# One burst of index sums per segment of 512 keys in an eight-core encoder block

**Trace summary.** How to read it: one execution, slowest core, us unless ns; L and a number is a source line. 1 busy time by engine, 2 the same in 40 slices (tenths; PEclk the granted TensorE clock), 3 DMA queues, 4 the chain that set the end, 5 groups by cost and what they waited for, 6 DMA issues and landing times.

```text
span 2819.6 us, 53229 instructions; the slowest of 8 cores (2812.5 to 2819.6 us)
## 1 busy us (share of the span) xinstructions
PE 2722.9 (97%) x18402; PEld 1411.9 (50%) x18402; DVE 1395.5 (49%) x2560; ACT 1122.7 (40%) x1992; POOL 165.3 (6%) x141
## 2 busy tenths in 40 slices
PE   3999999999999999999999999999999999999998
PEld 2554333333333458888888444444444444444443
DVE  3671476886886968888877223240121012112106
ACT  4771578777776137777788000030000000000002
POOL 1111000000000000000000000000000100000000
PEclk9999999999999999999999999999999999999999
DMA  8568176666566863433233999996837558582782
GB/s 202 186 174 151 34 113 104 118 117 117 118 102 120 155 151 55 84 75 65 44 85 40 187 168 167 144 138 82 105 46 78 72 75 105 60 98 41 83 109 120
DMA packets 345584, 301.89 MB, mean 107 GB/s; under 512 B 92912, under 2 KB 310000, under 8 KB 338032
## 3 DMA queue, kind: packets, MB, share of 16 engines
q0 software_dynamic: 215264, 147.43, 43.0%
q1 hardware_dynamic: 130064, 151.06, 19.6%
HBM read 383.49 MB, written 50.33 MB: 154 GB/s over the span
## 4 chain that ended last, share of the span: by engine, by line
PE 91%; DVE 3%; DMA 2%; issue 2%; ACT 2%; SPq 0%; DVEq 0%; POOL 0%; ACTq 0%; POOLq 0%
PE ps L106 51%; PE ps L612 15%; PE ps L722 5%; PE ps L708 4%; PE ps L563 4%; PE ps L690 4%; PE ps L609 2%; PE ps L626 2%; PE ps L644 2%; PE ps L540 1%; DVE arena L1087 1%; DMA arena<-w_in 1%; ACT arena L924 0%; ACT arena L956 0%; DMA arena<-arena 0%
## 5 line engine op out<-in xcount | busy, mean ns | idle before, releaser
L106 PE MATMUL ps<-arena 128*128 128x512 bf16 (+1 forms) x8256 | 1498.3, 339 | 10.2 <-DVE arena L1267 4.5
L106 PEld LDWEIGHTS ps<-arena 128*128 128x128 bf16 x8256 | 732.2, 98 | 745.3 <-issue 16.0
L612 PE MATMUL ps<-arena 128*128 128x512 bf16 x2048 | 462.4, 380 | 1.3 <-ACT arena L902 1.2
L1087 DVE TENSOR_SCALAR_CACHE_REDUCE arena<-arena 128x512 bf16<-128x512 f32 (+7 forms) x160 | 418.0, 2613 | 53.1 <-DMA arena<-arena 34.3
L924 ACT ACTIVATE arena<-ps,arena 128x512 bf16<-128x512 f32 x576 | 361.4, 692 | 147.5 <-PE ps L626 121.9
L956 ACT ACTIVATE arena<-ps 128x512 bf16<-128x512 f32 x576 | 338.5, 598 | 101.6 <-PE ps L708 73.4
L977 ACT ACTIVATE arena<-ps 128x512 f32<-128x512 f32 x88 | 52.5, 597 | 795.5 <-PE ps L106 795.5
L1267 DVE TENSOR_TENSOR arena<-ps,arena 128x512 bf16<-128x512 f32 x88 | 60.9, 692 | 540.7 <-PE ps L106 540.7
L612 PEld LDWEIGHTS ps<-arena 128*128 128x128 bf16 x2048 | 190.6, 98 | 245.4 <-issue 33.1
L1199 DVE TENSOR_TENSOR arena<-arena 128x512 bf16<-128x512 bf16 x576 | 233.1, 419 | 63.4 <-ACT arena L956 42.8
L722 PE MATMUL ps<-arena 128*128 128x129 bf16 x2304 | 229.6, 221 | 11.4 <-DVE arena L1199 9.6
(11 more groups left out here) (133 smaller groups left out, 1514.9 us busy)
## 6 DMA issues: line engine op xcount, KB each, us to landing
arena<-w_in POOLq DMA_DIRECT2D x22, 2048.0 KB, 23.2
arena<-x_all SPq DMA_DIRECT2D x38, 1024.0 KB, 5.7
arena<-w_ff_gate POOLq DMA_DIRECT2D x22, 1024.0 KB, 15.8
arena<-w_ff_up POOLq DMA_DIRECT2D x22, 1024.0 KB, 20.3
arena<-w_ff_down POOLq DMA_DIRECT2D x12, 1536.0 KB, 22.3
g_s<-arena SPq DMA_DIRECT2D x64, 256.0 KB, 4.3
arena<-g_s SPq DMA_DIRECT2D x64, 256.0 KB, 9.4
v_s<-arena SPq DMA_DIRECT2D x32, 256.0 KB, 3.1
```

The source lines that it names most:

```text
L106: last = pe.matmul(out, lhsT=lhsT(kc), rhs=rhs(kc), start=kc == 0, stop=kc == n - 1)
L612: mm = pe.matmul(ps[6 + u % 2][:, :], lhsT=WF[u // 8 % 2][:, kc, c * 128:(c + 1) * 128], rhs=xnT[:, kc, th * 512:(th + 1) * 512], start=kc ...
L1087: dve.tensor_scalar(out=Mtm[:, 0:nk], in0=sc[:, 0:nk], scalar1=mid[:, c], scalar2=0.0, op0=ALU.is_gt, op1=ALU.add, accum_out=cnt[:, cc]).t ...
```

**Starting point.**

| what | before |
|---|---|
| median of 3 runs | 2821.55 us (2818.54 to 2822.85) |
| profiled execution, time | 2820.66 us |
| its span, slowest core | 2819.6 us (cores 2812.5 to 2819.6) |
| TensorE matmul busy | 2722.9 us, 97% |
| ScalarE busy | 1122.7 us, 40% |
| VectorE busy | 1395.5 us, 49% |
| logits L626 x576, busy | 93.4 us |
| fill L612 x2048, busy | 462.4 us |
| fill L609 x512, busy | 122.4 us |
| ReLUs L924 x576 on ScalarE, busy | 361.4 us, idle before them 147.5 us |

**Task.**

```python
# per layer: h += (g_a*(y_a@w_oa) + g_b*(y_b@w_ob)) @ w_out ; then SwiGLU FFN ; final RMSNorm
proj = rms_norm(h, norm1_g) @ w_in            # z_a, q, c_kv, q_idx, k_idx, w_idx, gates
# indexer, per block of 128 queries, 16 index heads of width 64
logits = einsum("bthd,bsd->bths", qib, k_idx).astype(float32) * IDX_DIM ** -0.5
score = einsum("bth,bths->bts", wib.astype(float32) * IDX_HEADS ** -0.5, relu(logits))
score = where(adm[None], score, -inf)
_, sel = top_k(score, 256)                     # then latent attention over the chosen keys
```

**Modification.** The sums of a segment's 16 items are issued in one burst behind its last portion of fill (and behind the next segment's first four logits), in place of four groups of four. The ReLU results then need 16 buffers, where there were 8. The portions of fill ahead of the four groups of logits are 9, 15, 15 and 16 matmuls, where they were 13 or 14 each; their sum per segment stays. Each strip of the score bank still accumulates four items. ScalarE's waits for a free buffer reach 16 items back.

```diff
--- before.py
+++ after.py
@@ -156,7 +156,7 @@
     bounce = [V(112 * KB + s * 2 * KB, [512], F32) for s in range(4)]
     bounceb = [V(112 * KB + s * 2 * KB, [512], BF16) for s in range(4)]
     MT = V(120 * KB, [144, 128], BF16)
-    Rs = [V(88 * KB + s * KB, [512], BF16) for s in range(8)]
+    Rs = [V(a * KB, [512], BF16) for a in (88, 89, 90, 91, 92, 93, 94, 95, 157, 158, 159, 164, 165, 166, 167, 168)]
     sqv = V(156 * KB, [512], BF16)
     admb = V(160 * KB, [512], F32)
     Sm = [V(162 * KB + s * KB, [16, 32], BF16) for s in range(2)]
@@ -318,7 +318,7 @@
 
     def fill_mms(N):
 
-        return (N + 1) * NU_SC * 16 // NI
+        return (N + 1) * NU_SC * 16 // NI - (5, 3, 2, 0)[N // 4 % 4]
 
     MASK_AT = {fill_mms(items_before(i + 2) - 1) // 16: i for i in range(7)}
 
@@ -630,19 +630,21 @@
             ni = 16 * (i + 1)
             logits_four(i, 0)
             pe.wait_ge(v_dm, i + 1)
-            for n in range(0, ni, 4):
-                fill(fill_mms(items_before(i) + n + 3))
-                if n + 4 < ni:
-                    logits_four(i, n + 4)
-                sg = n // 16
-                seg = segs_before(i) + sg
-                if n % 16 == 0 and seg >= 2:
+            for n in range(0, ni, 16):
+                for m in range(4, 16, 4):
+                    fill(fill_mms(items_before(i) + n + m - 1))
+                    logits_four(i, n + m)
+                fill(fill_mms(items_before(i) + n + 15))
+                if n + 16 < ni:
+                    logits_four(i, n + 16)
+                seg = segs_before(i) + n // 16
+                if seg >= 2:
                     pe.wait_ge(a_sc, seg - 1)
-                for k in range(4):
+                for k in range(16):
                     N = items_before(i) + n + k
                     pe.wait_ge(a_R, N + 1)
-                    pe.matmul(ps[4 + seg % 2][32 * k:32 * k + 32, :], lhsT=Sm[i % 2][:, item(n + k)[2], :], rhs=Rs[N % 8],
-                              start=n % 16 == 0, stop=n % 16 == 12).then_inc(p_S, 1)
+                    pe.matmul(ps[4 + seg % 2][32 * (k % 4):32 * (k % 4) + 32, :], lhsT=Sm[i % 2][:, item(n + k)[2], :], rhs=Rs[N % 16],
+                              start=k < 4, stop=k >= 12).then_inc(p_S, 1)
 
         for i in range(8):
             scores(i)
@@ -919,9 +921,9 @@
                 sg, h = n // 16, n % 16
                 N = items_before(i) + n
                 act.wait_ge(p_L, N + 1)
-                if N >= 8:
-                    act.wait_ge(p_S, N - 7)
-                act.activation(out=Rs[N % 8], in_=ps[N % 4][:, :], func=AF.Relu, scale=absw[i % 2][:, item(n)[2]:item(n)[2] + 1]).then_inc(a_R, 1)
+                if N >= 16:
+                    act.wait_ge(p_S, N - 15)
+                act.activation(out=Rs[N % 16], in_=ps[N % 4][:, :], func=AF.Relu, scale=absw[i % 2][:, item(n)[2]:item(n)[2] + 1]).then_inc(a_R, 1)
                 if sg and h == 3:
                     score_copy(i, sg - 1)
                 if h % 4 == 0 and N:
```

**Predicted.** TensorE was taken to bound the stage from about 309 to 899 us. Saving 0.34 us less a 0.2 us stall in 26 segments gives 4 us, 9 if the stall hides; taking 6 gives 2815.5 us, range 2808 to 2823.

**Effect.** The kernel needs nearly the same time, 0.49% more.

The changed kernel takes 2835.29 us (median of 5 runs; before 2820.42 us beside it). The ratio to the kernel before is 1.0049 with a 95% interval of [1.0033, 1.0065]: slower by half a per cent. One of the five runs, at 3069.88 us, was in a slower state of one half of the chip and is left out of the ratio.

A forecast was written before the change was run, and what follows sets the result against it.

The forecast's parts named there:

- TensorE sets the pace and the stage's time reaches the end: From about 309 to 899 us TensorE hardly waits for ScalarE, so time saved on TensorE should shorten the whole kernel.
- a burst of 16 costs 0.98 us, so 0.34 us are saved in each of the later segments: Index sums on TensorE: one burst takes 0.98 us instead of 1.32; over all 36 segments 12 us at most.
- the wait of the four logits behind the portion of 9: After the burst and 9 fill matmuls, the eighth logit waits 0.2 us for ReLUs; some 26 segments lose 5 us.
- a term put at nothing: Fill on TensorE waiting for evictions of its units: the prediction names no such wait and counts no time for it.
- no change in the first ten segments: There an eviction has a second ScalarE operation of 0.63 us, ScalarE sets the pace, and no gain is counted.
- The way to the other side that was named: Strips' weight loads not hidden in the burst: each wave still costs 0.33 us, 7 us more, 2829 us; slower 0.12.

**Why the prediction was wrong.**

It forecast 2815.5 us with a range up to 2823, and the kernel takes 2835.29 (ratio 1.0049). The measured loss has two causes, and each alone is enough for nearly all of it. First, in the burst of 16 sums TensorE's sequencer passes a semaphore wait and a matmul each 126 ns, and it comes to them only behind the segment's last ReLU, so on the slowest core 22 of the 36 bursts take 1.44 us or more and not 0.98. Second, the portions of 9, 15, 15 and 16 fill matmuls give ScalarE too little time behind the burst and let fill run into PSUM banks not yet evicted. With one wait a burst and portions of 13 or 14 the kernel is faster than before (0.9973). With either cause put back it is slower: 1.0042 with the sixteen waits, 1.0045 with the uneven portions, 1.0049 with both. They overlap: a slow burst delays TensorE, so it waits less for the ReLUs, and a last portion of 16 gives the sequencer more lead, so the burst is less slow.

The account below splits the stage of scores and fill by what TensorE was at, from its matmuls' start times. The later 26 of the 36 segments are looked at apart from the first ten, beside which evicting a unit of fill takes a second ScalarE operation.

- **Right: TensorE sets the pace and the stage's time reaches the end.** The stage grew by 12.9 us and the kernel by 14.9 between medians.
- **Wrong, the largest step: a burst of 16 costs 0.98 us, so 0.34 us are saved in each of the later segments.** The figure is what the array needs, and with a single wait a burst all 36 took 0.98 us. In the changed kernel the sums of the later 26 segments took 35.0 us, where 25.5 were reckoned and 35.4 were spent before: next to nothing was saved there. The 0.33 us that four sums took before was read as the array's price alone. There four sums are few enough to be lined up during the fill in front, which hides the sequencer's 126 ns for each; sixteen behind four logits are not. Where the fourth logit ahead had waited for its ReLU, in the kernel before with the uneven portions, four sums took 0.62 us as well.
- **Mis-sized, and near by luck: the wait of the four logits behind the portion of 9.** The forecast was 0.2 us for each of 26 segments, 5 us; these logits took 18.5 us in them, where 14.0 were spent before, so 4.5. It was that small only because the slow burst gave ScalarE time. With the burst at the 0.98 us that the forecast reckoned with, the same logits took 24.0 us, 10 us more than before and twice the forecast. With 18 ReLU buffers in place of 16 that fell to 17.5 us, so most of it is the late start of the ReLUs.
- **Missed, a term put at nothing: fill waits longer for evictions.** Fill took 9.3 us more over the stage with the same matmuls, and 8.9 of them stand in front of the first matmul of a unit, which needs a bank whose eviction stands behind the group's first ReLU. The prediction counted the portions only as time between logits; it didn't ask where in a portion a unit ends. About half comes from the portions: put alone into the kernel before they raise these waits from 6.2 to 10.5 us, as a portion about as long as a unit meets the same place twice running. The other half comes from the burst: with it and portions of 13 or 14 they are 10.7 us. The four sums that stood between logits and fill are gone, and a unit that ends three matmuls into a portion waits 0.50 us where it waited 0.17.
- **Wrong: no change in the first ten segments.** They took 183.5 us in place of 180.9. The sums did gain 4.8 us there, but logits lost 4.4 and fill 3.1.
- **The way to the other side that was named** was that weight loads are not hidden in the burst, 0.33 us for every four sums, and 2829 us. The outcome was on that side, by another mechanism: the same weight loads are in the burst with one wait, and it takes 0.98 us. What made it long was the sixteen waits.

A step that would have caught half of it: the portions are an edit of their own. Put alone into the kernel before, they cost 1.01%, with 23.6 of the stage's 27.8 us more in the logits behind the portion of 9. In that kernel ScalarE needs 2.91 us from the start of a group's first ReLU to the end of its fourth, and the first starts only 0.54 us behind the group's first logit, so the last ends 3.45 us behind it. The fourth of the next logits needs its bank, and TensorE reaches those logits after 0.54 us of logits, 0.33 of sums and 9 x 0.216 + 0.1 = 2.0 of fill, 2.9 us together.

What stays open: no run moved the evictions ahead of a group's first ReLU, so that fill's waits end with such a step is argued from the traces and not shown. With one wait and portions of 13 or 14 they are still 11.2 us, and another 3.5 us are lost where a block's last burst follows fill directly and its single wait holds all sixteen sums for the last ReLU.

**What to carry to other kernels.**

Gathering small matmuls into one burst saves changes of shape only if the sequencer can line them up ahead: count waits and matmuls at the pace the trace shows for the pair (126 ns here), from the moment at which the last wait in front can pass, and put one wait on the last producer where sixteen stand, if work in front of the burst covers that producer. When work is moved between portions, reckon the shortest portion against the whole chain that the other engine must finish under it, with its late start behind the burst. And look where the units end in the portions: a portion as long as a unit meets the same unfinished eviction again, and work taken out from in front of a portion brings every such end nearer to the eviction.

**What the runs showed of the hardware.**

- TensorE's sequencer took 126 ns for each pair of semaphore wait and matmul in a burst, more than twice the 57 ns (0.226 us for four) at which the array took sums that were ready. With one wait in place of sixteen, the sixteen sums went through in 0.98 us behind the same four logits.
- Sixteen 128x32 matmuls over four column strips took 0.98 us with four in each strip, accumulating on one another: 4 x 0.216 + 0.11 us. Accumulating four sums in each strip and loading weights for each of the sixteen cost nothing that shows.
